# A two-layer diffusion trunk with routed experts: where the last gate product is applied, and which engine adds the residual

### What does this kernel compute?

```python
for i in range(DEPTH):                      # DEPTH = 2
    sh1, sc1, g1, sh2, sc2, g2 = split(silu_c @ ada_w[i] + ada_b[i])
    ...
    x = x + g1 * y                          # y: attention
    h2 = _modulate(_rmsnorm(x, norm2_g[i]), sh2, sc2)
    ...
    out = _hier_moe(tokens, ...)            # sum over two experts of weight * (silu(h@w_g) * (h@w_u)) @ w2
    x = x + g2 * out[:b * n].reshape(b, n, d)
return x
```

### Which lines change?

In layer 1 the expert units and the fallback block are evicted as in layer 0, one half by VectorE and one by ScalarE, without the gate. The last part multiplies by the gate instead, one more VectorE pass over each tile. The addition of x goes to GpSimd for the even tiles and stays on VectorE for the odd ones. The y tiles have four buffers, so loads 4 to 7 wait for the gate product of the tile that had the buffer. The load of the gate row moves from the start of layer 1's expert stage to the loads ahead of the last part. GpSimd drains before it signals the end of the expert stage.

```diff
--- before.py
+++ after.py
@@ -167,13 +167,10 @@
     s_phase = sem("s_phase")
     phases = {}
 
-    def phase_end(eng, drain=True):
+    def phase_end(eng):
 
         phases[eng] = phases.get(eng, 0) + 1
-        if drain:
-            eng.drain().then_inc(s_phase, 1)
-        else:
-            eng.sem_inc(s_phase, 1)
+        eng.drain().then_inc(s_phase, 1)
         eng.wait_ge(s_phase, 5 * phases[eng])
 
     class Chain:
@@ -1692,8 +1689,6 @@
 
     def sp_moe(sp, l):
         sp.wait_ge(s_xg[0], xg_count(l, 0))
-        if l:
-            sp.dma_start(fg[:, :], mod_d[1, 0:1, 5 * D:].broadcast_to([P, D])).then_inc(s_fg, 16)
         sp_moe_loads(sp, l, HEAD, 10 ** 6)
         sp_fallback(sp, l)
 
@@ -1827,7 +1822,7 @@
             if i < nu:
                 silu(i)
                 take_x(i + 1)
-            if i and l == 0:
+            if i:
                 take_y(i - 1)
         act_fallback(act, l)
 
@@ -1856,13 +1851,7 @@
             dve.wait_ge(s_y0, base + i + 1)
             if ys_need(l, i):
                 dve.wait_ge(s_ys[i % 2], ys_need(l, i))
-            if l == 0:
-                nc.vector.tensor_copy(yo[:, i % 2, 0:HALF], psum[:, 5, :]).then_inc(s_yd, 1)
-            else:
-                dve.wait_ge(s_fg, 16)
-                nc.vector.tensor_tensor(yo[:, i % 2, 0:HALF], psum[:, 5, :], fg[:, 0:HALF], ALU.mult).then_inc(s_yd, 1)
-                dve.wait_ge(s_used, used_by(l, i, "down"))
-                nc.vector.tensor_tensor(yo[:, i % 2, HALF:], psum[:, 6, :], fg[:, HALF:], ALU.mult).then_inc(s_ya, 1)
+            nc.vector.tensor_copy(yo[:, i % 2, 0:HALF], psum[:, 5, :]).then_inc(s_yd, 1)
 
         take_x(0)
         dve_shares(dve, l)
@@ -1878,7 +1867,7 @@
         dve_fallback(dve, l)
 
     s_ow, s_ox, s_ope, s_oea, s_oed, s_oys, s_oidx = [sem(n) for n in ("s_ow", "s_ox", "s_ope", "s_oea", "s_oed", "s_oys", "s_oidx")]
-    s_ow2, s_fg = sem("s_ow2"), sem("s_fg")
+    s_ow2 = sem("s_ow2")
     counts = {}
 
     def fallback_loop(eng, l, body):
@@ -1976,10 +1965,7 @@
             act.wait_ge(s_ope, 4 * B + 6)
             nc.scalar.activation(xT[:, 0:4, :], psum[:, 2, :].rearrange("p (b n) -> p b n", b=4), ACT.Copy).then_inc(s_oea, 1)
             act.wait_ge(s_ope, 4 * B + 8)
-            if l == 0:
-                nc.scalar.activation(yof[:, HALF:], psum[:, 6, :], ACT.Copy).then_inc(s_oea, 1)
-            else:
-                act.sem_inc(s_oea, 1)
+            nc.scalar.activation(yof[:, HALF:], psum[:, 6, :], ACT.Copy).then_inc(s_oea, 1)
         fallback_loop(act, l, body)
 
     def dve_fallback(dve, l):
@@ -1994,20 +1980,15 @@
             dve.wait_ge(s_ope, 4 * B + 7)
             nc.vector.tensor_copy(hT2[:, :, :], psum[:, 4, :].rearrange("p (b n) -> p b n", b=4)).then_inc(s_oed, 1)
             dve.wait_ge(s_ope, 4 * B + 8)
-            if l == 0:
-                nc.vector.tensor_copy(yof[:, 0:HALF], psum[:, 5, :]).then_inc(s_oed, 1)
-            else:
-                nc.vector.tensor_tensor(yof[:, :], psum[:, 5:7, :].rearrange("p b n -> p (b n)"), fg[:, :], ALU.mult).then_inc(s_oed, 1)
+            nc.vector.tensor_copy(yof[:, 0:HALF], psum[:, 5, :]).then_inc(s_oed, 1)
         fallback_loop(dve, l, body)
 
-    s_fin, s_fyin = [sem("s_fin0"), sem("s_fin1")], [sem(f"s_fyin{n}") for n in range(TX)]
-    s_fw, s_fm, s_fx = sem("s_fw"), sem("s_fm"), sem("s_fx")
+    s_fin, s_fyin = [sem("s_fin0"), sem("s_fin1")], [sem(f"s_fyin{n}") for n in range(4)]
+    s_fw, s_fm, s_fx, s_fxp, s_fg = sem("s_fw"), sem("s_fm"), sem("s_fx"), sem("s_fxp"), sem("s_fg")
     s_fst = sem("s_fst")
     A = Arena("last")
     fy = A("y", [P, 4, 2, D])
-    fu = nc.alloc_sbuf_tensor_at("last_u", [P, TX, D], F32, offset=arena0_at + 6 * 4 * D * 4)
-    fyb = nc.alloc_sbuf_tensor_at("last_yb", [P, 3, 2, D], F32, offset=arena0_at + 6 * 4 * D * 4 + 4 * TX * D)
-    at_y = lambda t: fy[:, t % 4] if t < 4 or t == 7 else fyb[:, t - 4]
+    fu = A("u", [P, TX, D])
     SPARE = next(n for n in range(4, RING - 1) if not {n, n + 1} & {fallback_slot(1, part) for part in range(3)})
     fxb = nc.alloc_sbuf_tensor_at("last_xb", [P, 5, D], F32, offset=arena0_at + SPARE * 4 * D * 4)
 
@@ -2018,20 +1999,21 @@
 
         for t in range(3):
             sp.dma_start(fxa[:, t], xs_d[t * P:(t + 1) * P, :]).then_inc(s_fin[0], 16)
+        sp.dma_start(fg[:, :], mod_d[1, 0:1, 5 * D:].broadcast_to([P, D])).then_inc(s_fg, 16)
         sp.wait_ge(s_used, used_by(1, len(UNITS[1]) - 1, "down"))
         for t in range(3, TX):
             sp.dma_start(fxb[:, t - 3], xs_d[t * P:(t + 1) * P, :]).then_inc(s_fin[1], 16)
 
     def sp_last(sp):
         for t in range(TX):
-            if t == 7:
-                sp.wait_ge(s_fm, 4)
-            sp.dma_start(at_y(t), y_d[t * 2 * P:(t + 1) * 2 * P, :].rearrange("(p c) n -> p c n", c=2)).then_inc(s_fyin[t], 16)
+            if t >= 4:
+                sp.wait_ge(s_fm, t - 3)
+            sp.dma_start(fy[:, t % 4], y_d[t * 2 * P:(t + 1) * 2 * P, :].rearrange("(p c) n -> p c n", c=2)).then_inc(s_fyin[t % 4], 16)
 
     def act_last(act):
         for t in range(TX):
-            act.wait_ge(s_fyin[t], 16)
-            nc.scalar.activation(fu[:, t], at_y(t)[:, 0], ACT.Copy, scale=wsel[:, 0, t:t + 1]).then_inc(s_fw, 1)
+            act.wait_ge(s_fyin[t % 4], 16 * (t // 4 + 1))
+            nc.scalar.activation(fu[:, t], fy[:, t % 4, 0], ACT.Copy, scale=wsel[:, 0, t:t + 1]).then_inc(s_fw, 1)
             if t >= 2:
                 store_out(act, t - 2)
         store_out(act, TX - 2)
@@ -2039,18 +2021,31 @@
         act.wait_ge(s_fst, 16 * TX)
 
     def store_out(act, t):
-        act.wait_ge(s_fx, t + 1)
+        if t % 2:
+            act.wait_ge(s_fx, t // 2 + 1)
+        else:
+            act.wait_ge(s_fxp, t // 2 + 1)
         act.dma_start(out[0, t * P:(t + 1) * P, :], fu[:, t]).then_inc(s_fst, 16)
 
     def dve_last(dve):
-        dve.wait_ge(s_fin[0], 48)
-        dve.wait_ge(s_fin[1], 80)
+        dve.wait_ge(s_fg, 16)
         for t in range(TX):
             dve.wait_ge(s_fw, t + 1)
             u = fu[:, t]
-            nc.vector.scalar_tensor_tensor(u, at_y(t)[:, 1], wsel[:, 1, t:t + 1], u, ALU.mult, ALU.add).then_inc(s_fm, 1)
-            dve.wait_ge(s_fm, t + 1)
-            nc.vector.tensor_tensor(u, last_x(t), u, ALU.add).then_inc(s_fx, 1)
+            dvec.link(dve, nc.vector.scalar_tensor_tensor(u, fy[:, t % 4, 1], wsel[:, 1, t:t + 1], u, ALU.mult, ALU.add))
+            nc.vector.tensor_tensor(u, u, fg[:, :], ALU.mult).then_inc(s_fm, 1)
+            if t % 2:
+                dve.wait_ge(s_fm, t + 1)
+                dve.wait_ge(s_fin[0], 48)
+                dve.wait_ge(s_fin[1], 80)
+                nc.vector.tensor_tensor(u, last_x(t), u, ALU.add).then_inc(s_fx, 1)
+
+    def pool_last(pool):
+        pool.wait_ge(s_fin[0], 48)
+        pool.wait_ge(s_fin[1], 80)
+        for t in range(0, TX, 2):
+            pool.wait_ge(s_fm, t + 1)
+            nc.gpsimd.tensor_tensor(fu[:, t], last_x(t), fu[:, t], ALU.add).then_inc(s_fxp, 1)
 
 
     with nc.Block() as block:
@@ -2076,7 +2071,8 @@
                 pool_route(pool, l)
                 phase_end(pool)
                 pool_moe(pool, l)
-                phase_end(pool, False)
+                phase_end(pool)
+            pool_last(pool)
 
         @block.tensor
         def _(pe):
```

### Where does the old version spend its time?

One profiled execution on the slowest core, in us unless ns is written; L12 is line 12 of the kernel. 1 busy time (PEld: TensorE's weight loads), 2 busy tenths in 40 slices (PEclk: granted clock), 3 DMA queues, 4 the chain that ended last, 5 costly groups with the idle time before them and its releaser, 6 DMA issues.

```text
span 3048.5 us, 38635 instructions
## 1 busy us (share of the span) xinstructions
PE 2747.7 (90%) x15193; PEld 1492.4 (49%) x15193; DVE 1300.3 (43%) x2435; ACT 768.2 (25%) x1723; POOL 659.0 (22%) x911
## 2 busy tenths in 40 slices
PE   6999999999998996999999869979999869987983
PEld 2444433888886553333333334468875523422321
DVE  3544310898986454111111154479984521110113
ACT  2211100676775110000000053146650000000001
POOL 2555300455554211000000034510001100000000
PEclk9999999999999996999999979989999879998997
DMA  6334567423323227999999685243323299999997
GB/s 253 111 101 138 165 246 238 100 53 84 73 53 123 98 90 297 378 386 426 405 380 427 261 301 137 78 126 62 57 51 109 84 416 377 384 396 425 397 397 294
DMA packets 199413, 684.33 MB, mean 224 GB/s; under 512 B 26688, under 2 KB 122096, under 8 KB 166208
## 3 DMA queue, kind: packets, MB, share of 16 engines
q1 hardware_dynamic: 101344, 583.01, 51.3%
q10 hardware_dynamic: 84896, 61.07, 6.3%
q0 software_dynamic: 12992, 37.77, 3.2%
HBM read 607.81 MB, written 83.43 MB: 227 GB/s over the span
## 4 chain that ended last, share of the span: by engine, by line
PE 74%; DMA 14%; DVE 7%; issue 2%; ACT 2%; POOL 1%; SPq 1%; ACTq 0%; POOLq 0%; DVEq 0%
PE psum L446 18%; PE psum L1765 14%; DMA moe_ring<-in_e_w 11%; PE psum L1321 8%; PE psum L1780 8%; PE psum L993 4%; PE psum L945 4%; PE psum L1120 3%; PE psum L1107 2%; PE psum L950 2%; PE psum L1148 2%; PE psum L413 1%; PE psum L1742 1%; PE psum L1310 1%; PE psum L1946 1%
## 5 line engine op out<-in xcount | busy, mean ns | idle before, releaser
L1765 PE MATMUL psum<-moe_ring,moe_xT 128*32 128x512 f32 (+2 forms) x3744 | 614.2, 620 | 54.0 <-DMA moe_ring<-in_e_w 51.8
L446 PE MATMUL psum<-qkv_w,act_hT 128*128 128x512 f32 x1376 | 613.4, 599 | 1.4 <-ACT act_hT L547 1.3
L1765 PEld LDWEIGHTS psum<-moe_ring,moe_xT 128*32 128x32 f32 (+2 forms) x3744 | 206.0, 125 | 431.3 <-issue 428.4
L446 PEld LDWEIGHTS psum<-qkv_w,act_hT 128*128 128x128 f32 x1376 | 257.2, 192 | 310.0 <-issue 307.7
L1780 PE MATMUL psum<-moe_ring,moe_hT 128*32 128x512 f32 (+2 forms) x1872 | 301.7, 606 | 13.3 <-DMA moe_ring<-in_e_w 12.5
L1849 DVE TENSOR_TENSOR moe_hh<-psum,moe_sg 128x512 f32<-128x512 f32 x42 | 29.0, 692 | 628.1 <-PE psum L1765 628.1
L1321 PE MATMUL psum<-wo,out_oT 128*128 128x512 f32 x576 | 255.3, 598 | 1.8 <-DVEq L1368 1.4
L1817 ACT ACTIVATE moe_sg<-psum 128x512 f32<-128x512 f32 x42 | 25.1, 597 | 770.2 <-PE psum L1765 770.2
L1052 DVE TENSOR_REDUCE att_nmax<-psum 128x1 f32<-128x1280 f32 (+1 forms) x160 | 204.2, 1276 | 28.2 <-PE psum L945 27.2
L945 PE MATMUL psum<-att_kT,att_q 128*128 128x512 f32 (+1 forms) x832 | 197.4, 369 | 10.0 <-ACTq L174 5.1
L1008 ACT ACTIVATE att_prob<-psum,att_nmax 128x1280 f32<-128x1280 f32 (+1 forms) x160 | 185.1, 1157 | 56.5 <-DVE att_nmax L1052 53.0
(11 more groups left out here) (249 smaller groups left out, 3303.0 us busy)
## 6 DMA issues: line engine op xcount, KB each, us to landing
moe_ring<-in_e_w SPq DMA_DIRECT2D x192, 2048.0 KB, 19.4
ada_w<-in_ada_w SPq DMA_DIRECT2D x48, 1024.0 KB, 6.5
qk_d<-qkv_stg ACTq DMA_DIRECT2D x112, 256.0 KB, 2.8
att_q<-qk_d SPq DMA_DIRECT2D x32, 640.0 KB, 12.4
att_q<-qk_d SPq DMA_DIRECT2D x64, 256.0 KB, 5.2
qkv_w<-in_a_wqkv SPq DMA_DIRECT2D x6, 2048.0 KB, 9.9
att_kT<-qk_d SPq DMA_DIRECT2D x32, 320.0 KB, 5.8
prep_y<-y_d SPq DMA_DIRECT2D x10, 1024.0 KB, 7.4
```

Of the source, the lines that this page charges most:

```text
L446: ins = nc.tensor.matmul(psum[:, u.par, :], hT[:, k, u.t * P:(u.t + 1) * P], qw[:, u.C % 2, k], start=(k == 0), stop=(k == KD - 1))
L1765: ins = nc.tensor.matmul(psum[part, bank, :], xT[:, 4 * half + k, part], ring[:, CHUNK[l][r, half] % RING, k, bank * DE:(bank + 1) * DE], ...
```

### What were the times without the change?

| | us |
|---|---|
| median of 3 runs | 3047.72 |
| lowest, highest | 3042.4, 3050.3 |
| the profiled execution | 3050.3, its span 3048.5 |
| busy PE, VectorE, ScalarE, GpSimd | 2747.7, 1300.3, 768.2, 659.0 |
| chain that ended last | PE 74%, DMA 14%, DVE 7% |

### What happened to the run time?

The kernel now needs 0.52% more time.

| | us |
|---|---|
| median before, beside it | 3048.93 (3042.4 to 3050.81) |
| median after | 3065.47 (3060.97 to 3067.51) |
| ratio after to before | 1.0052, 95% interval 1.0039 to 1.0065 |
| profiled execution after | 3065.03, its span 3063.2 |

The change makes the kernel 0.52% slower, about 16 us. The spans of the two profiles differ by 14.7 us, and the two timelines say where.

A forecast was written before the change was run, and what follows sets the result against it. The prediction took loads as the last part's limit before, VectorE after; its terms 0.8 - 0.5 + 0.3 - 0.6 = 0 on 3048 gave 3048 us, range 3041 to 3055, with 0.86 for within 0.3%.

The forecast's parts named there:

- the addition on GpSimd: Last part, even tiles: GpSimd adds x in 2.34 us, taking 1.23 us a tile off VectorE without slowing it.
- the drains: GpSimd's two drains, before it signals the end of each expert stage: a few tenths, +0.3 us in the sum.
- VectorE's last part: Eight token tiles after layer 1's last scatter: VectorE becomes the limit, ending at 3046.2 against 3045.4, +0.8 us.
- The term for its operations: VectorE in the last part: 8 x (1.28 + 1.23) + 4 x 1.23 = 25.0 us, plus 0.4 gaps and 0.5 wait.
- in the same stage: Evidence from the kernel before: GpSimd's addition takes 2.34 us while VectorE keeps 1.225 us in one stage.
- its strongest way to the other side: GpSimd's additions slow VectorE by a third, +8 us, plus other DMA queue order: 3059 us; slower by over 0.3%: 0.09.
- wanted three tiles later: Last part: each GpSimd addition's result is needed only three tiles later, so its 2.34 us cost nothing.
- The halved eviction of the fallback block: Ahead of the last part, one 1.23 us eviction becomes two parallel halves of 0.7 us: -0.5 us.
- The four y buffers: Last part: load t waits for the product of tile t-4; load 7 issued near 3032, not 3029.7, at no cost.
- The expert stage of layer 1: Layer 1's expert loop: VectorE and ScalarE mostly idle, DMA engines 96% busy.
- The new place of the gate load: Behind the fallback weights, the 0.5 MB load hides under the fallback's matmuls.
- The gain of 0.6 us: Taking the 0.5 MB gate load from the start of layer 1's expert loop: up to 1.3 us, -0.6 in the sum.

### Why was the prediction wrong?

The forecast was no change, with the losses and gains in balance; measured were 16 us more. The main cause has two halves of about the same size: in the last part VectorE and GpSimd hold each other up, so that VectorE's stretch there grew by 7.8 us where 0.8 was forecast, and GpSimd's two new drains stand on the path that sets the end (7.5 us). With both taken out, the kernel is within noise of the one before (ratio 1.0007). The steps that failed are the addition on GpSimd, taken as free for VectorE, and the drains, taken at 0.3 us.

**VectorE's last part, sized at +0.8 us, cost 7.8 us.** The prediction was right that VectorE would become the limit of the last part and would work without a break. The term for its operations (25.0 us, with 0.9 for gaps and one wait, from 3020.27 to 3046.2) took every gate product at 1.23 us. Four of the eight took 3.25 us, each while GpSimd added x to the tile before. With the additions moved from GpSimd to VectorE all products were 1.23 us, and the stretch fell from 32.9 to 29.8 us in spite of four more operations. With the gate read from PSUM the products were 1.22 us beside a working GpSimd, and the addition that reads two SBUF tiles was held instead, for 2.00 us. So GpSimd's additions and VectorE's operations with two SBUF inputs exclude each other: whoever starts second waits until about the other's end. GpSimd beside a VectorE operation that had started 0.16 us earlier took 3.3 us in place of 2.34, and where GpSimd was first, VectorE's 1.28 us operation took 3.1.

The Trainium skill, SBUF — State Buffer, section "SBUF: two separate sides", has this rule: VectorE and GpSimd share one pair of ports, as an exclusive lock for the whole instruction, and a VectorE operation with two SBUF inputs takes part in it against a GpSimd operation that reads SBUF. The traces agree in all three points: two SBUF inputs held (3.25 us), one SBUF and one PSUM input not held (1.22 us), and the first to start keeps it.

With operations that wait for each other like this, the durations in the kernel before give an estimate: in a pair of tiles GpSimd's 2.34 us start when the odd tile's first operation has ended, and the odd tile's product and addition only after that, so a pair takes about 1.28 + 1.23 + 1.28 + 2.34 + 1.23 + 1.23 = 8.6 us and not 6.3; measured were 8.2.

**The evidence used for the opposite was misread.** The prediction argued that GpSimd's 128 x 1024 addition takes 2.34 us and VectorE's operations 1.225 us "in the same stage". The averages were right, but the two never ran at the same time: beside none of GpSimd's 18 additions was VectorE at work on a 128 x 1024 tile (beside two of them it ran three operations of 0.2 us each, on 36 columns at most). The timeline of the kernel before in that stage shows VectorE through, and then idle for 3.38 us, when GpSimd begins:

```profile
1010.69 1.28 DVE L1404 SCALAR_TENSOR_TENSOR postb_hm<-postb_x,postc_rs,post_bc 128x1024 f32<-128x1024 f32 x1 [1.31 <-POOL postc_rs L623]
...
1012.05 2.34 POOL L1447 TENSOR_TENSOR postb_h<-postb_hm,post_bc 128x1024 f32<-128x1024 f32 x1 [1.40 <-DVE postb_hm L1404]
...
1015.35 0.20 DVE L1380 TENSOR_TENSOR logits<-psum,brt 128x36 f32<-128x36 f32 x1 [3.38 <-PE psum L1310]
```

Elsewhere in the same trace they do meet. A one-column operation of GpSimd takes 0.57 us with VectorE idle and 1.53 us beside a VectorE addition, ending 0.44 us after it. Another, which reads a single SBUF operand, takes 0.22 us with VectorE idle and 1.18 us beside a VectorE product, so GpSimd's side needs no second SBUF input to be held:

```profile
1762.08 1.23 DVE L718 TENSOR_TENSOR prep_u<-prep_u,tail_g 128x1024 f32<-128x1024 f32 x1
1762.21 1.18 POOL L622 TENSOR_SCALAR pss<-pss 128x1 f32<-128x1 f32 x1 [13.82 <-ACT prep_sq L539]
1763.34 1.23 DVE L719 TENSOR_TENSOR prep_u<-tail_x,prep_u 128x1024 f32<-128x1024 f32 x1
1763.48 1.53 POOL L623 TENSOR_TENSOR prs<-pss,neghalf 128x1 f32<-128x1 f32 x1
...
1776.85 0.22 POOL L622 TENSOR_SCALAR pss<-pss 128x1 f32<-128x1 f32 x1 [2.17 <-ACT prep_sq L539]
1777.15 0.57 POOL L623 TENSOR_TENSOR prs<-pss,neghalf 128x1 f32<-128x1 f32 x1
```

The prediction did name a slowing of VectorE by GpSimd's additions as its strongest way to the other side, but gave slower a chance of only 0.09. Its 8 us for it are close to the 7.8 us measured in part by luck: it had all of VectorE's operations a third slower, where the trace has four long ones and the others at their usual length. Its total of 3059 us added a price for another order in the DMA queues, and nothing for the drains, which are the other half.

One more reading was off, at no cost. GpSimd's result was said to be wanted three tiles later; by the code it is two, as the store of tile t stands in ScalarE's queue right behind the product of tile t + 2. ScalarE did wait there (its product of tile 2 ended at 3032.20, GpSimd's addition for tile 0 at 3033.21, the store went out at 3033.24), but VectorE had no gap from it.

**The two drains, sized at "a few tenths" (0.3 us in the sum), cost 7.5 us.** GpSimd drains before it signals the end of each expert stage, and every engine waits for that signal. The drain came behind the last scatter's landing and took 4.07 us in layer 0 and 3.42 us in layer 1, both on the chain that sets the end. With only the drains taken out, the ratio to the kernel before fell from 1.0052 to 1.0025, and the stretch from the scatter to the first load went back from 7.01 to 3.56 us. The prediction gave no row for its figure, and the kernel before has no drain of GpSimd in that place. GpSimd's eight other drains there took from 0.04 to 6.26 us, with a median of 1.49 us, which forbade "a few tenths" as a safe figure. Why a drain takes this long behind a scatter that has landed stays open.

**What was right.** The halved eviction of the fallback block: -0.46 us in the trace against -0.5. The four y buffers: with GpSimd out of the last part VectorE ran without a gap on them. The expert stage of layer 1, where the DMA engines stay 96% busy: unchanged. The new place of the gate load: from the first y load to VectorE's first operation it is 6.08 us, 6.07 before. The gain of 0.6 us that the sum has for taking that load from the start of the stage can't be told from noise; the stretch that holds it got 0.7 us shorter between the two profiles. With the drains and GpSimd's additions both taken out, the rest of the change measured 1.0007 (0.9992 to 1.0021) against the kernel before: what remains in the trace is VectorE's extra work, 29.8 us instead of 25.1, less 0.5, and these 4.2 us lie inside that interval.

### What carries over to other kernels?

Before an addition is moved from VectorE to GpSimd, look in the timeline for a moment in which both work on SBUF tiles; the averages of a stage don't show whether they ever meet. Where VectorE's operation reads two SBUF tiles and GpSimd's reads SBUF too, their times added up here instead of overlapping. Reading one operand from PSUM took VectorE's product out of the exclusion (1.22 us beside a working GpSimd). A drain is an operation with a price of its own: behind a scatter issued by GpSimd, in front of a barrier, it was microseconds here, and in this kernel GpSimd already waits for the scatter's landing on a semaphore before it signals.

### What did the runs show of the hardware?

A held operation is not shown as idle time but as a long one: the product is listed with 3.25 us busy, the idle time before it as 0.3 us for all eight. A drain of GpSimd behind a finished scatter took 4.07 and 3.42 us; placed right behind the scatter's issue it shows 1.22 us, and the queue then rests for 4.0 us, of which about 2.2 are the landing of the scatter. Against the kernel without a drain this costs 1.8 us there, so the row of the drain alone doesn't tell its price.
